# Expert layers: all weight units as three rounded products, their splits run across steps, four of 24 low parts made by GpSimd

## The chip, the cores and the metric

The kernel runs on one core of one Trainium2 chip. The metric is the time of one launch in device microseconds. A core has TensorE (PE, matrix products), VectorE (DVE), ScalarE (ACT), GpSimd (POOL) and SyncE (SP), which issues transfers. Each has its own queue and works it off in order; they meet at semaphores.

## The reference

One step of a hybrid decoder over 4096 prompt rows and 64 sample rows of width 1024. Attention, a gated linear mixer and memory attention come first; the change concerns only the last part, the mixture of experts. A router picks 4 of 32 experts for each row, and then

```python
def moe_block(xb, p):
    ...
    h = lax.ragged_dot(xb[tok], p['w1'], sizes) + p['b1'][eid_s]
    glu = jnp.minimum(h[:, 0::2], SWIGLU_LIMIT)
    lin = jnp.clip(h[:, 1::2], -SWIGLU_LIMIT, SWIGLU_LIMIT)
    act = glu * jax.nn.sigmoid(SWIGLU_ALPHA * glu) * (lin + 1.0)
    out = lax.ragged_dot(act, p['w2'], sizes) + p['b2'][eid_s]
    out = out * gates.reshape(-1)[order][:, None].astype(out.dtype)
    return jax.ops.segment_sum(out, tok, num_segments=xb.shape[0])
```

with w1 [1024, 2048] and w2 [1024, 1024] for each expert, all in f32.

## The kernel before

The program works through phases one after the other (projection, dilated attention, gated linear attention, sample attention, memory, mixing and routing, slots, experts). `slots` sorts the routed rows by expert into tiles of 128 rows, NTL = 162 of them, padded for the worst case; `te` holds each tile's expert, whether that expert is new, and whether the tile has rows.

`experts` takes one tile in each step. The second layer lags by one step: step t makes the first layer of tile t and the second layer of tile t - 1, so that the activation between them has time. `lagged` runs steps 0 and 1, then a loop over pairs of steps; a pair without rows takes the branch `idle`, which only moves the semaphores on. GpSimd's and SyncE's loops have no such branch.

A product in f32 can be made in two ways. Plain: f32 operands (L2788). Split: operand a is rounded to a_hi (type fp32r), the rest a_lo = a - a_hi is rounded too, and three products are summed in PSUM: hi x hi, hi x lo, lo x hi (`products`, L2776). The weights are split in units of [128, 1024]: ScalarE copies a unit to `w_hi` (L2600 for w1, L2608 for w2), VectorE subtracts to get `w_lo` (L2683, L2690); both are rings of six slots. Before the change three of the eight 128-row blocks of w1 are plain (NATIVE = 3) and five are split, which gives U1 = 10 units; w2 is split whole, 8 units. The input tile is turned by TensorE through PSUM (`t_ps`, L2764), and taken out by ScalarE as `xT` for the plain blocks (L2622) and `xT_hi` (L2624), with `xT_lo` by VectorE (L2695). The activation `lin` is turned in the same way to `aT_hi` (L2633) and `aT_lo` (L2703).

VectorE's queue in a step: six low parts, aT_lo, four low parts, six of w2, two additions h + b1 into `hb` (L2715), xT_lo, the last two low parts of w2, y = y_ps x gate + gated bias (L2723), then the activation: two minima (L2728, L2729), a product (L2731), after ScalarE's sigmoid (L2648) the last product (L2734). TensorE's queue: 12 plain products, the turn of `lin`, ten units, the turn of the next x, eight units of w2.

GpSimd gathers the rows of a later tile by an indirect transfer (L2547) and adds y to the output by another (L2556). ScalarE copies the row indices for both (`point`, L2613). SyncE loads the weights of a new expert, w1 in four chunks of 2 MB, w2 in four of 1 MB, each when its last reader before is done.

Of the kernel before, what the change touches and what calls it, by code (L numbers as in the profile page):

```python
# [2405 lines left out]
def experts(nc, XN, TBL, GT, TE, w1, b1, w2, b2, Y):  # L2406


    NATIVE = 3
    U1 = 2 * (KD - NATIVE)  # L2410
    RING = 6
    F32R = mybir.dt.float32r
    with ExitStack() as ctx:  # L2413
# [3 lines left out]
        te = ph.sb("te", [1, 3, NTL], I32)  # L2417
        gt = ph.sb("gt", [P, NTL])
        idx, to = ph.sb("idx", [P, 1], I32), ph.sb("to", [P, 1], I32)
# [5 lines left out]
        xT = ph.sb("xT", [P, NATIVE, P])  # L2425
        xT_hi, xT_lo = ph.sb("xT_hi", [P, KD - NATIVE, P], F32R), ph.sb("xT_lo", [P, KD - NATIVE, P], F32R)
# [28 lines left out]

        def lagged(eng, step, idle):

            eng.wait_ge(te_in, 16)
            step(at(eng, 0), True, False)
            step(at(eng, 1), True, True)  # L2460
            with eng.Fori(1, NTL // 2) as it:

                live = eng.value_load(te[0:1, 2, bass.ds(Pair(eng, it).value(2, -1), 1)], min_val=0, max_val=1)
                with eng.If(live):
                    pair = Pair(eng, it)
                    for k in range(2):
                        step(Turn(pair, k), True, True)
# [6 lines left out]
        def _(sp):  # L2474
            ph.grant(sp)
            sp.dma_start(te[:, :, :], TE.unsqueeze(0)).then_inc(te_in, 16)
# [52 lines left out]
            with sp.Fori(1, NTL // 2) as it:  # L2529
                pair = Pair(sp, it)  # L2530
                for k in range(2):
                    step(Turn(pair, k))

        @block.gpsimd
        def _(pool):
            make_identity(pool, ident)
            pool.memset(tbl[:, NTL:NTL + 2], 0)
            pool.dma_start(tbl[:, 0:NTL], TBL).then_inc(tbl_in, 16)  # L2538
# [11 lines left out]

            def add_rows(t):
# [14 lines left out]
            step(at(pool, 0), False)  # L2566
# [316 lines left out]
```

## Time and profile before

| | us |
|---|---|
| median of 3 runs | 10589.32 |
| lowest, highest | 10586.41, 10596.64 |
| the profiled execution, its own time | 10594.87 |
| its span | 10593.2 |
| PE busy | 9561.9 (90%) |
| DVE busy | 7239.2 (68%) |
| ACT busy | 4721.9 (45%) |
| POOL busy | 751.6 (7%) |

The span is the time from the first to the last instruction of the profiled execution. A busy share is a mean over all phases; the expert phase starts at about 4995 us and fills the rest. A stall is found in the chain of waits, which goes back from the last instruction to what released it each time. In rows of the timeline the first number is the start, the second the duration, "xN" means that N instructions of the same form were merged, and the bracket is the idle time of the engine before it with what ended it. An instruction's recorded duration includes time in which it is held up after its start.

### The profile page before, as it was taken

The numbers are of one execution on the slowest core, as the hardware profiler recorded it, in microseconds if no ns is written. First come the engines' busy times: TensorE is split into PE (matmuls) and PEld (weight loads), VectorE is DVE, ScalarE is ACT, GpSimd is POOL, SyncE is SP. The second block draws the span as 40 slices with busy tenths as digits, with TensorE's granted clock in tenths as the row PEclk, the third lists the DMA queues.
The fourth block names the chain that finished last, engine by engine and source line by source line (L and its number), as shares of the span: only waits on it lengthen the run. The fifth ranks groups of instructions, "written<-read, shape, count | busy, mean of one in ns | idle before, by whom it ended". The sixth has DMA issues, their size and how long they took to land.

```text
span 10593.2 us, 140697 instructions
## 1 busy us (share of the span) xinstructions
PE 9561.9 (90%) x42008; PEld 6899.1 (65%) x42009; DVE 7239.2 (68%) x10517; ACT 4721.9 (45%) x7253; POOL 751.6 (7%) x624
## 2 busy tenths in 40 slices
PE   6989978886576999975999999999999999999996
PEld 5767867875433555543777777777777777777774
DVE  4445446666723555635888888888888888888885
ACT  1223335562111111110666666666666666666663
POOL 0100000001000000000000000000000000000001
PEclk9999988887788999977999999999999999999998
DMA  7321133333333111111333424242433343333333
GB/s 279 126 79 74 72 106 96 99 113 101 120 122 107 66 64 66 60 48 46 99 88 129 135 83 136 82 135 83 134 93 126 117 137 101 117 101 117 101 117 85
DMA packets 286128, 1101.33 MB, mean 104 GB/s; under 512 B 42899, under 2 KB 53254, under 8 KB 246118
## 3 DMA queue, kind: packets, MB, share of 16 engines
q1 hardware_dynamic: 177606, 756.89, 20.0%
q0 software_dynamic: 54576, 196.54, 8.2%
q10 hardware_dynamic: 53872, 147.02, 3.8%
q8 instruction: 33, 0.54, 0.0%
q14 instruction: 41, 0.34, 0.0%
HBM read 2722.46 MB, written 288.92 MB: 284 GB/s over the span
## 4 chain that ended last, share of the span: by engine, by line
PE 52%; DMA 1%; issue 0%; ACT 0%; POOLq 0%; DVE 0%; POOL 0%; ACTq 0%; DVEq 0%
PE ex_hps L2776 19%; PE ex_yps L2776 15%; PE ex_hps L2788 15%; PE ex_tps L2764 2%; DMA out<-ex_y,ex_to 1%; DMA ex_xg<-x_rows,ex_idx 0%; ACT ex_to L2613 0%; DMA ex_gt<-slot_gates 0%; POOLq L2413 0%; DVE ex_y L2723 0%; POOL ex_tbl L2538 0%; ACT ex_xT_hi L2624 0%; POOLq L2568 0%; POOLq L2555 0%; ACTq L2613 0%
## 5 line engine op out<-in xcount | busy, mean ns | idle before, releaser
L2683 DVE TENSOR_TENSOR ex_w_lo<-ex_w,ex_w_hi 128x1024 fp32r<-128x1024 f32 x1500 | 1754.0, 1219 | 117.0 <-ACT ex_w_hi L2600 91.2
L2600 ACT ACTIVATE ex_w_hi<-ex_w 128x1024 fp32r<-128x1024 f32 x1500 | 1504.8, 1052 | 213.7 <-PE ex_hps L2776 190.1
L2788 PE MATMUL ex_hps<-ex_w,ex_xT 128*128 128x512 f32 x3600 | 1571.0, 593 | 2.2 <-ACT ex_xT_hi L2624 1.6
L2690 DVE TENSOR_TENSOR ex_w_lo<-ex_w,ex_w_hi 128x1024 fp32r<-128x1024 f32 x1192 | 1445.4, 1223 | 124.6 <-ACT ex_w_hi L2608 14.8
L2608 ACT ACTIVATE ex_w_hi<-ex_w 128x1024 fp32r<-128x1024 f32 x1192 | 1266.2, 1062 | 333.7 <-PE ex_hps L2776 271.0
L2788 PEld LDWEIGHTS ex_hps<-ex_w,ex_xT 128*128 128x128 f32 x3600 | 683.4, 190 | 805.1 <-issue 791.8
L2776 PE MATMUL ex_hps<-ex_w_hi,ex_xT_hi 128*128 128x512 f32 x3000 | 938.5, 394 | 0.0
L2776 PE MATMUL ex_hps<-ex_w_lo,ex_xT_hi 128*128 128x512 f32 x3000 | 927.2, 390 | 0.0
L2776 PE MATMUL ex_hps<-ex_w_hi,ex_xT_lo 128*128 128x512 f32 x3000 | 924.2, 389 | 0.0
L2776 PE MATMUL ex_yps<-ex_w_hi,ex_aT_hi 128*128 128x512 f32 x2384 | 747.5, 395 | 0.0
L2776 PE MATMUL ex_yps<-ex_w_hi,ex_aT_lo 128*128 128x512 f32 x2384 | 735.3, 390 | 0.0
L2776 PE MATMUL ex_yps<-ex_w_lo,ex_aT_hi 128*128 128x512 f32 x2384 | 735.2, 390 | 0.0
L2648 ACT ACTIVATE ex_hb<-ex_glu 128x1024 f32<-128x1024 f32 x150 | 176.2, 1175 | 1235.7 <-DVE ex_glu L2728 1235.7
L548 PE MATMUL p_zps<-p_w_hi,p_xT_hi 128*128 128x512 f32 x1584 | 639.3, 404 | 31.0 <-DVE p_w_lo L513 17.6
L2776 PEld LDWEIGHTS ex_hps<-ex_w_hi,ex_xT_lo 128*128 128x128 f32 x3000 | 563.1, 188 | 120.9
L2776 PEld LDWEIGHTS ex_hps<-ex_w_lo,ex_xT_hi 128*128 128x128 f32 x3000 | 563.0, 188 | 119.2
L2723 DVE SCALAR_TENSOR_TENSOR ex_y<-ex_yps,ex_gt,ex_b_gated 128x1024 f32<-128x1024 f32 x149 | 191.2, 1283 | 651.2 <-PE ex_yps L2776 651.2
L548 PE MATMUL p_zps<-p_w_lo,p_xT_hi 128*128 128x512 f32 x1584 | 625.4, 395 | 0.0
L548 PE MATMUL p_zps<-p_w_hi,p_xT_lo 128*128 128x512 f32 x1584 | 624.3, 394 | 0.0
L2776 PEld LDWEIGHTS ex_hps<-ex_w_hi,ex_xT_hi 128*128 128x128 f32 x3000 | 552.2, 188 | 106.1 <-issue 0.5
L694 ACT ACTIVATE dl_pr<-dl_sm,dl_ms 128x256 f32<-128x256 f32 (+1 forms) x768 | 363.0, 473 | 415.8 <-DVE dl_ms L747 415.8
L2776 PEld LDWEIGHTS ex_yps<-ex_w_hi,ex_aT_lo 128*128 128x128 f32 x2384 | 447.5, 188 | 94.5
(428 smaller groups left out, 14198.6 us busy)
## 6 DMA issues: line engine op xcount, KB each, us to landing
ex_w<-in_exp_w SPq DMA_DIRECT2D x648, 2048.0 KB
ex_w<-in_exp_w SPq DMA_DIRECT2D x644, 1024.0 KB
ex_b<-in_exp_b SPq DMA_DIRECT2D x162, 1024.0 KB
ex_b<-in_exp_b SPq DMA_DIRECT2D x161, 512.0 KB
dl_qkv<-z_rows SPq DMA_DIRECT2D x96, 512.0 KB
p_x<-in_x_prompt SPq DMA_DIRECT2D x64, 512.0 KB
out<-in_cache_swa_k SPq DMA_DIRECT2D x8, 4080.0 KB
out<-in_cache_swa_v SPq DMA_DIRECT2D x8, 4080.0 KB
```

What stands on the lines that cost most here:

```text
L548: ins = pe.matmul(z_ps[c][:, :], x[:, p, k, :], w[:, k, c * CH:(c + 1) * CH], start=(k == 0 and i == 0), stop=(k == KD - 1 and i == 2))
L694: ins = act.activation(pr[:, h, j, 0:w], sm[:, h, j, 0:w], ACT.Exp, bias=ms[:, p, a - AH:a - AH + 1], scale=SCALE, accum_out=ms[:, p, a:a ...
L2600: act.activation(w_hi[:, u % RING, :], unit1(u), ACT.Copy).then_inc(u1_hi, 1)
L2608: act.activation(w_hi[:, (U1 + k) % RING, :], w2_sb[:, k, :], ACT.Copy).then_inc(u2_hi, 1)
L2648: act.activation(hb[:, 0:2 * FF:2], glu[:, :], ACT.Sigmoid, scale=ALPHA).then_inc(sig_ready, 1)
L2683: dve.tensor_tensor(w_lo[:, u % RING, :], unit1(u), w_hi[:, u % RING, :], ALU.subtract).then_inc(u1_lo, 1)
L2690: dve.tensor_tensor(w_lo[:, (U1 + k) % RING, :], w2_sb[:, k, :], w_hi[:, (U1 + k) % RING, :], ALU.subtract).then_inc(u2_lo, 1)
L2723: dve.scalar_tensor_tensor(y[:, :], y_ps[:, :], gt[:, bass.ds(b.t, 1)], b2_gated[:, :], ALU.mult, ALU.add).then_inc(y_taken, 1)
L2764: ins = pe.transpose(t_ps[:, k * P:(k + 1) * P], src[:, k * P:(k + 1) * P], ident[:, :])
L2776: ins = pe.matmul(out[:, at_:at_ + 512], a[:, k, :], w[:, slot, c * 512:(c + 1) * 512], start=(n == 0 and i == 0), stop=(n == KD - 1 and i ...
L2788: ins = pe.matmul(h_ps[:, c * 512:(c + 1) * 512], xT[:, k, :], w1_sb[:, k, c * 512:(c + 1) * 512], start=(k == 0), stop=False, skip_group_ ...
```

## The change

All eight blocks of w1 are split now: U1 = 16 units, with w2's eight U = 24 in a step, numbered in one row. The plain products, `xT` and their semaphores are gone, xT_hi and xT_lo are 1024 columns wide. One count per purpose takes the place of one per layer: `hi_done`, `lo_by_dve`, `lo_by_pool`, `used`.

The splits run across steps: at the end of step t ScalarE makes the high parts 0 to 5 of tile t + 1, and VectorE its low parts 0 to 3, between the parts of the activation. GpSimd makes the low parts of the units 5, 10, 18 and 21 (BY_POOL); it does so in every step, with rows or without. The add of y to the output moves from one step after its first layer to two (`add_rows(t.prev.prev)`), behind GpSimd's low parts 5 and 10, and the gather goes behind 18 and 21. y itself is computed by VectorE as the last thing of the step. SyncE waits for TensorE's `used` before it loads a chunk anew, and the load of `te` waits for GpSimd's constants.

```diff
-    NATIVE = 3
-    U1 = 2 * (KD - NATIVE)
+    U1, U = 2 * KD, 3 * KD
     RING = 6
+    BY_POOL = (5, 10, 18, 21)
...
+            def lo(t, u):
+                pool.wait_ge(hi_done, t.of(U, u))
+                pool.tensor_tensor(w_lo[:, u % RING, :], source(u), w_hi[:, u % RING, :], ALU.subtract
+                                   ).then_inc(lo_by_pool, 1)
...
-            def step(t, before):
+            def step(t, before, two_before):
+                lo(t, 5)
+                lo(t, 10)
+                if two_before:
+                    add_rows(t.prev.prev)
+                if before:
+                    lo(t, 18)
+                    lo(t, 21)
+                else:
+                    pool.drain()
+                    pool.sem_inc(lo_by_pool, 2)
                 gather(t.next.next)
-                if before:
-                    add_rows(t.prev)
...
# ScalarE
+            def step(t, before):
                 b = t.prev
+                hi(t, range(RING, 11))
                 if before:
                     act.wait_ge(a_turned, b.now)
+                    wait(act, used, b.of(U, U - 1))
+                    act.activation(flat(aT_hi), t_ps[:, :], ACT.Copy).then_inc(aT_hi_ready, 1)
+                hi(t, range(11, U1))
                 if before:
+                    hi(t, range(U1, U1 + RING))
                 take_x(t.next)
                 point(idx, t.next.next, idx_ready)
                 if before:
+                    hi(t, range(U1 + RING, U))
                     gated_bias(b)
...
+                act.wait_ge(glu_ready, t.now)
+                act.activation(hb[:, 0:2 * FF:2], glu[:, :], ACT.Sigmoid, scale=ALPHA).then_inc(sig_ready, 1)
+                hi(t.next, range(0, RING - 1))
+                if before:
                     wait(act, y_added, b.added)
                     point(to, b, to_ready)
+                hi(t.next, range(RING - 1, RING))
...
# VectorE
+            def step(t, before):
                 b = t.prev
+                lo(t, range(4, 11))
                 if before:
                     dve.wait_ge(aT_hi_ready, b.now)
+                    dve.tensor_tensor(flat(aT_lo), t_ps[:, :], flat(aT_hi), ALU.subtract).then_inc(aT_ready, 1)
+                lo(t, range(11, U1))
                 if before:
+                    lo(t, range(U1, U1 + 5))
...
+                dve.wait_ge(used, t.of(U, U1 - 1))
+                for c in range(2):
+                    cols = slice(c * 1024, (c + 1) * 1024)
+                    ins = dve.tensor_tensor(hb[:, cols], h_ps[:, cols], b1_sb[:, cols], ALU.add)
+                ins.then_inc(h_taken, 1)
                 if before:
+                    lo(t, (U1 + 5,))
+                take_x(t.next)
+                dve.drain()
+                wait(dve, a_turned, t.back1)
+                dve.tensor_scalar(glu[:, :], hb[:, 0:2 * FF:2], LIMIT, None, ALU.min).then_inc(glu_ready, 1)
+                dve.tensor_scalar(lin[:, :], hb[:, 1:2 * FF:2], LIMIT, -LIMIT, ALU.min, ALU.max)
+                if before:
+                    lo(t, range(U1 + 6, U))
+                lo(t.next, range(0, 2))
+                dve.drain()
+                dve.scalar_tensor_tensor(lin[:, :], lin[:, :], 1.0, glu[:, :], ALU.add, ALU.mult)
+                lo(t.next, range(2, 3))
+                dve.drain()
+                dve.wait_ge(sig_ready, t.now)
+                dve.tensor_tensor(lin[:, :], lin[:, :], hb[:, 0:2 * FF:2], ALU.mult).then_inc(a_ready, 1)
+                lo(t.next, range(3, 4))
+                if before:
                     dve.wait_ge(b2_ready, b.now)
                     wait(dve, y_added, b.added)
+                    dve.wait_ge(used, t.of(U, U - 1))
                     dve.scalar_tensor_tensor(y[:, :], y_ps[:, :], gt[:, bass.ds(b.t, 1)], b2_gated[:, :], ALU.mult, ALU.add
                                              ).then_inc(y_taken, 1)
...
# TensorE
-            def step(t, this, before):
+            def step(t, before):
                 b = t.prev
+                pe.wait_ge(xT_ready, t.now)
+                wait(pe, h_taken, t.back1)
+                for u in range(0, RING):
+                    products(t, u)
                 if before:
                     pe.wait_ge(a_ready, b.now)
                     turn8(lin).then_inc(a_turned, 1)
+                for u in range(RING, U1):
+                    products(t, u)
                 if before:
                     pe.wait_ge(aT_ready, b.now)
                 turn_x(t.next)
                 if before:
                     wait(pe, y_taken, b.back1)
+                    for u in range(U1, U):
+                        products(t, u)
```

In `lo` of VectorE the units of BY_POOL are passed over. The branch `idle` of each engine moves the new semaphores by as much as the step would.

## Rows read from the trace of the kernel before

**Rows 1.** The page: span, busy time of each engine, GB/s in 40 slices.
```profile
span 10593.2 us, 140697 instructions
PE 9561.9 (90%) x42008; PEld 6899.1 (65%) x42009; DVE 7239.2 (68%) x10517; ACT 4721.9 (45%) x7253; POOL 751.6 (7%) x624
GB/s 279 126 79 74 72 106 96 99 113 101 120 122 107 66 64 66 60 48 46 99 88 129 135 83 136 82 135 83 134 93 126 117 137 101 117 101 117 101 117 85
```
**Rows 2.** Stretches: busy us of each engine (instructions), granted PE clock, DMA share, GB/s.
```profile
7600.00:8600.00 1000.00, 1000.00 (x4034) 721.06 (x4033) 831.83 (x740) 624.67 (x683) 83.29 (x55) 1.00 0.36 115
1800.00:2400.00 600.00, 525.37 (x3873) 470.31 (x3874) 389.45 (x479) 339.66 (x1199) 31.86 (x59) 0.86 0.34 105
```
**Rows 3.** Chain of waits in order of time, one step: start us, us, what.
```profile
8001.83 10.30 PE ex_hps L2788 x24
8012.13 0.87 PE ex_tps L2764 x8
8013.00 13.65 PE ex_hps L2776 x60
...
8027.53 10.91 PE ex_yps L2776 x48
8038.44 10.30 PE ex_hps L2788 x24
```
**Rows 4.** The page's groups by line: busy us, mean ns of one, idle before.
```profile
L2776 PE MATMUL ex_hps<-ex_w_lo,ex_xT_hi 128*128 128x512 f32 x3000 | 927.2, 390 | 0.0
L2723 DVE SCALAR_TENSOR_TENSOR ex_y<-ex_yps,ex_gt,ex_b_gated 128x1024 f32<-128x1024 f32 x149 | 191.2, 1283 | 651.2 <-PE ex_yps L2776 651.2
```
**Rows 5.** Timeline of one step, ScalarE: start us, us, line, what.
```profile
8005.57 5.79 ACT L2600 ACTIVATE ex_w_hi<-ex_w 128x1024 fp32r<-128x1024 f32 x6 [0.22 <-issue]
```
**Rows 6.** Timeline of one step, VectorE and one row of GpSimd.
```profile
8002.07 1.28 DVE L2723 SCALAR_TENSOR_TENSOR ex_y<-ex_yps,ex_gt,ex_b_gated 128x1024 f32<-128x1024 f32 x1 [4.34 <-PE ex_yps L2776]
8003.45 0.69 DVE L2728 TENSOR_SCALAR ex_glu<-ex_hb 128x1024 f32<-128x1024 f32 x1
8004.06 0.69 DVE L2729 TENSOR_SCALAR ex_lin<-ex_hb 128x1024 f32<-128x1024 f32 x1
8004.19 2.02 POOL L2556 DMA_INDIRECT out<-ex_y,ex_to  x1 [10.15 <-DVE ex_y L2723]
8004.82 1.23 DVE L2731 SCALAR_TENSOR_TENSOR ex_lin<-ex_lin,ex_glu 128x1024 f32<-128x1024 f32 x1
8006.12 1.24 DVE L2734 TENSOR_TENSOR ex_lin<-ex_lin,ex_hb 128x1024 f32<-128x1024 f32 x1
8007.73 6.90 DVE L2683 TENSOR_TENSOR ex_w_lo<-ex_w,ex_w_hi 128x1024 fp32r<-128x1024 f32 x6 [0.37 <-ACT ex_w_hi L2600]
8014.55 1.22 DVE L2703 TENSOR_TENSOR ex_aT_lo<-ex_tps,ex_aT_hi 128x1024 fp32r<-128x1024 f32 x1
...
8028.93 2.35 DVE L2715 TENSOR_TENSOR ex_hb<-ex_hps,ex_b 128x1024 f32<-128x1024 f32 x2
```
**Rows 7.** One line of the first phase, GpSimd: durations in ns, least, median, most.
```profile
L348 POOL TENSOR_TENSOR p_z<-p_z,p_qkg x33: 2340/2405/2416, 99.9 to 678.6; 128x1024 f32<-128x1024 f32 x33
```
**Rows 8.** Gated linear attention: timelines of GpSimd and VectorE, and line 1089's durations.
```profile
2465.24 0.69 DVE L1089 TENSOR_TENSOR gl_sc<-gl_st,gl_ec 128x512 f32<-128x512 f32 x1
2465.33 1.75 POOL L988 TENSOR_TENSOR gl_gr<-gl_zb,gl_gout 128x512 f32<-128x512 f32 x1 [0.95 <-DMA gl_zb<-z_rows]
2519.22 1.26 POOL L988 TENSOR_TENSOR gl_gr<-gl_zb,gl_gout 128x512 f32<-128x512 f32 x1 [9.24 <-DVE gl_ob L1078]
2519.30 1.74 DVE L1089 TENSOR_TENSOR gl_sc<-gl_st,gl_ec 128x512 f32<-128x512 f32 x1 [0.16 <-issue]
L1089 DVE TENSOR_TENSOR gl_sc<-gl_st,gl_ec x32: 685/1564/1740, 2465.2 to 2792.4; 128x512 f32<-128x512 f32 x32
```
**Rows 9.** Timeline of GpSimd in the idle steps at the end.
```profile
10508.58 1.59 POOL L2556 DMA_INDIRECT out<-ex_y,ex_to  x1 [3.70 <-ACT ex_to L2613]
10510.67 0.97 POOL L2547 DMA_INDIRECT ex_xg<-x_rows,ex_idx  x1 [0.50 <-issue]
10515.90 1.59 POOL L2556 DMA_INDIRECT out<-ex_y,ex_to  x1 [4.26 <-ACT ex_to L2613]
```

More of the change, by code:

```diff
@@ L2454, in wait, with source, low, freed @@
                 eng.wait_ge(sem, value)
+        def source(u):
+            return w1_sb[:, u // 2, u % 2 * D:(u % 2 + 1) * D] if u < U1 else w2_sb[:, u - U1, :]
+        def low(t, u):
+            if u in BY_POOL:
+                return lo_by_pool, t.of(len(BY_POOL), BY_POOL.index(u))
+            return lo_by_dve, t.of(U - len(BY_POOL), u - sum(x < u for x in BY_POOL))
+        def freed(eng, t, u):
+            wait(eng, used, t.of(U, u - RING) if u >= RING else t.prev.of(U, U + u - RING))
         def lagged(eng, step, idle):
             eng.wait_ge(te_in, 16)
-            step(at(eng, 0), True, False)
-            step(at(eng, 1), True, True)
+            step(at(eng, 0), False)
+            step(at(eng, 1), True)
             with eng.Fori(1, NTL // 2) as it:
@@ L2466, in lagged @@
                     for k in range(2):
-                        step(Turn(pair, k), True, True)
+                        step(Turn(pair, k), True)
                 with eng.Else():
@@ L2693, in take_x @@
-            def take_x(t):
-                dve.wait_ge(xv_ready, t.of(2, 1))
-                dve.tensor_tensor(flat[1], t_ps[:, NATIVE * P:KD * P], flat[0], ALU.subtract).then_inc(xT_ready, 1)
-            def step(t, this, before):
-                b = t.prev
-                if this:
-                    lo1(t, range(0, 6))
+                    if u not in BY_POOL:
+                        dve.wait_ge(hi_done, t.of(U, u))
+                        dve.tensor_tensor(w_lo[:, u % RING, :], source(u), w_hi[:, u % RING, :], ALU.subtract
+                                          ).then_inc(lo_by_dve, 1)
@@ L2769, in turn_x, with products @@
                 turn8(xg).then_inc(x_turned, 1)
-            def products(out, cols, k, hi, lo, slot, n):
+            def products(t, u):
+                out, cols, hi, lo = (h_ps, u % 2 * D, xT_hi, xT_lo) if u < U1 else (y_ps, 0, aT_hi, aT_lo)
+                k = u // 2 if u < U1 else u - U1
+                pe.wait_ge(*low(t, u))
                 for i, (a, w) in enumerate(((hi, w_hi), (hi, w_lo), (lo, w_hi))):
@@ L2808, in step @@
                     wait(pe, y_taken, b.back1)
-                    for k in range(KD):
-                        pe.wait_ge(u2_lo, b.of(8, k))
-                        ins = products(y_ps, 0, k, aT_hi, aT_lo, (U1 + k) % RING, k)
-                        ins.then_inc(u2_used if k < KD - 1 else y_ready, 1)
+                    for u in range(U1, U):
+                        products(t, u)
+                else:
+                    pe.wait_ge(used, t.of(U, U1 - 1))
+                    pe.sem_inc(used, KD)
             def idle(t):
```

225 lines of the change are left out of this document (73 added, 152 removed).

## The prediction

> **What bounds the kernel now.** The page comes first: TensorE is busy for 90% of the span, VectorE for 68% [rows 1]. That share is a mean over all phases, so the expert phase has to be read alone. The table of stretches gives for 1000 us in its middle PE 1000.00, DVE 831.83, ACT 624.67, POOL 83.29 and a granted clock of 1.00, which is the level of 2.4 GHz [rows 2]. TensorE never rests there. The chain of waits, in order of time, shows one step of that phase with nothing but TensorE in it: from 8001.83 to 8038.44, 36.6 us [rows 3]. It splits into 10.30 for the three plain f32 row blocks of w1, 13.65 for ten units of three rounded products, 10.91 for eight more, and two groups of eight transposes at 0.87. A unit (a [128, 1024] slice of weight) so costs 1.365 us, and a plain row block, which equals two units, 10.30 / 3 = 3.43. The second product groups of the page give the number of such steps: 3000 / 20 = 150 first layers and 149 second layers (the count of the y rows) [rows 4].
>
> **TensorE's part.** Three plain blocks go, six units come: -10.30 + 6 x 1.365 = -2.1 us. The new step has 24 x 1.365 + 2 x 0.87 = 34.5 us of TensorE work against 36.6. If nothing else were late, 149 x -2.1 = -313 us.
>
> **ScalarE's part.** Six high parts more, each 0.95 us from start to start (six in 5.79) [rows 5]. ScalarE is busy for 624.67 of 1000 us [rows 2], 22.9 of a step of 36.6; with 6 x 0.95 that is 28.6 of 34.5: it fits, and costs nothing. The high parts 0 to 5 now run in the step before, in time that the engine had spent waiting.
>
> **VectorE's part.** This is the step of the argument that decides, so I add up its new queue for one step, each piece from start to start in the timeline of one step [rows 6]:
> - A low part: six start at 8007.73 and the next instruction at 8014.55, so 6.82 / 6 = 1.137. There are 24 - 4 = 20 of them (18 before): 22.7.
> - aT_lo 1.14, and xT_lo now 1024 columns wide instead of 640, so the same: 2.3.
> - The two additions into hb: 2.35 - 0.08 = 2.3. (0.08 is by how much an instruction starts before the end of the last: 1.22 against 1.137.)
> - The two minima 0.61 each: 1.2. The product and the last product 1.15 each: 2.3. Three drains, 0.15 to 0.18 each (8004.06 + 0.61 to 8004.82; 8002.07 + 1.20 to 8003.45): 0.5. y: 1.2.
> Sum 32.5 us. Alone it would lie under TensorE's 34.5, 94% full.
>
> **GpSimd's part.** Four low parts per step. The nearest row is its TENSOR_TENSOR on 128x1024 f32, 2405 ns in the median of 33 [rows 7]; what it writes is f32 there and rounded f32 here, of the same size. Its own queue, 4 x 2.4 with 2.02 for the add to the output [rows 6] and 0.97 for the gather [rows 9], is 12.6 us of a step, far from a bound. What matters is what it does to VectorE. Before the change GpSimd has no elementwise instruction in this phase, so the price is taken from another phase, where both engines work on SBUF at once. There GpSimd multiplies from 2519.22 to 2520.48, and a VectorE tensor_tensor with both inputs in SBUF, started at 2519.30, takes 1.74 us instead of 0.69 and ends 0.56 after GpSimd's [rows 8]. The form takes 685 ns at the least and 1564 in the median of 32, so this is the habit, not an accident. The reverse stands beside it: GpSimd's instruction that starts at 2465.33 while VectorE's runs (2465.24 to 2465.93) takes 1.75 instead of 1.26 and ends 1.15 after VectorE's [rows 8]. So the two take turns, whole instructions at a time. Every low part reads w and w_hi, both in SBUF; so do the two products; the two minima stay in SBUF too, and I count them with the rest.
> One GpSimd low part then pushes VectorE's next one back by: GpSimd's 2.40 less the 0.11 of its start that passes before it has its turn (1.26 - 1.15), plus VectorE's 1.22 - 0.13, in place of 1.137, which is 2.25 us. It relieves VectorE of 1.137. Four of them: 9.0 us. New step of VectorE: 32.5 + 9.0 = 41.5 us, 4.9 more than the whole step of before. Without the help VectorE would have had 24 low parts, 32.5 + 4.5 = 37.0: the four moved parts cost it more than they save.
> The Trainium skill (SBUF — State Buffer, SBUF: two separate sides) calls the port pair that VectorE and GpSimd share "an exclusive lock", held for the full instruction, against VectorE operations with two SBUF inputs too. Taken to the letter, the full 2.40 us each time, the step would be 32.5 + 9.6 = 42.1 and the time about 11480; the rows let a little of both starts overlap, and I keep to them.
>
> **How much of this can hide.** VectorE's hb, aT_lo, xT_lo and y read PSUM, 5.8 us in all, and may run beside GpSimd. In the order of the queues, a GpSimd low part becomes ready when its high part is done, which is in the middle of a run of low parts for units 10 and 18; only unit 5 (near y) and unit 21 (near hb) have such a neighbour. At best that hides 1.2 + 2.3 = 3.5 us, a step of 38.0. At worst nothing. VectorE as the bound is the engine that is never idle, and GpSimd waits for a running low part to end and goes in between; I take nothing hidden. With TensorE late by then, its own 34.5 us have 7 us of slack.
>
> **Moved waits.** y is stored from the second step after, and the high parts of units 0 to 5 no longer open the step: this is what removes ScalarE's and VectorE's late start, and costs nothing while VectorE is the bound. A weight chunk is loaded when TensorE has used its last unit (`used`, 4j + 3), not when a low part is made; the first is wanted a whole step later. DMA is busy for 0.36 of this stretch [rows 2], so I cost it at nothing. If the cover were gone, one chunk of 2.1 MB at the page's best 279 GB/s [rows 1], 7.5 us, at each of 31 changes of expert would be 230 us at most.
>
> **The idle steps at the end.** 162 tiles less 150 leaves 12 steps without rows. Now they cost 7.3 us each, the beat of the adds to the output (10508.58, 10515.90) [rows 9]. GpSimd's new step has no branch for them: it makes its four low parts all the same. Then its queue is the beat: 4 x 2.4 + 1.59 + 0.97 = 12.2 us, or 15 if units 5 and 10 wait for the next step's handshakes. I take 13: 12 x 5.7 = +70 us.
>
> **The sum.** 149 x 4.9 = 730, and 70, on the profiled execution's 10594.9: 11395. That execution lies 5.5 us over the median 10589.3, so 11390.
>
> **Rivals.**
> *TensorE stays the bound, the two engines do not hinder each other.* For it: VectorE alone would have 32.5 of 34.5 us, and the rows of contention are of another phase and half the width. Against: 32 rows of the same kind of instruction. With 0.2 for handovers: 149 x -1.9 = -283, +70: 10375.
> *Half hidden.* GpSimd's parts fall beside VectorE's PSUM instructions. With units 5 and 21 hidden, 38.0 us: 10870. If all 5.8 us were hidden it would be 35.7, and 10525 with the idle steps; the order of the queues speaks against it. The steps come out as long as now (36.6 less 0.5, to make good the idle steps) only if 5.4 of the 5.8 us hide.
> *TensorE loses its clock.* This one ends above my range. Where TensorE is busy for 0.88 of a stretch the granted clock was 0.86 (1800 to 2400) [rows 2], and here it would be busy for 34.5 / 41.5 = 0.83, with waits of 2 to 3 us behind a GpSimd turn. If eight units a step ran at the 1.2 GHz level they would take 8 x 1.365 = 10.9 us more, 6.9 to 7 of which the slack takes: 45.4 a step, 11975. Against: single waits are short, and the work goes on at once after each.
> The skill's page on TensorE (TensorE: Matmul & The Clock Gate, The HAM clock gate) says that the default is throttled and activity releases it; by it a TensorE that waits in pieces could fall back, as in this last rival.
>
> **How the numbers follow.** The forecast (VectorE with GpSimd's turns, 38 to 43.7 us a step) gets 0.78; no hindrance 0.09; more than 3.5 us hidden 0.05; the clock 0.06; other delays above (a late gather, late weights) 0.02. The range is the forecast's: 38.0 gives 10870, and 43.7 with idle steps of 15 us gives 10589 + 1058 + 94 = 11740. A measurement of this kernel can tell about 0.2%. Faster: 0.09 and a part of the half-hidden case, 0.10. Within 0.2%: 0.02. Slower: 0.88.
>
> **What would show it.** In the profile after: VectorE close to 100% busy in the steps (blocked time counts as busy), TensorE near 83% there; low parts on VectorE in two sizes, 1.22 us and 3.4 us, four long per step; GpSimd's low parts at 2.4 us or, where they wait for VectorE, longer; TensorE waiting for w_lo. Idle steps at the end 12 us and more apart. Wrong would be: low parts on VectorE all at 1.22 beside GpSimd's (first rival); matmuls of 512 columns at twice their spacing (the clock). A step under 38 us would say that my order of turns is wrong.

## The result, and the profile after

The changed kernel takes 11047.1 us in the median of 4 runs against 10592.9 of the kernel before: a ratio of 1.043 (95% interval 1.0415 to 1.044), so 4.3% slower. The forecast was 11390, with a range of 10870 to 11740. The direction and the place were right. The size was not: 454 us came where 797 were forecast.

First the page of the changed kernel: its span, the busy times, and three groups (busy us, mean ns of one, idle before).

```profile
span 11032.6 us, 148836 instructions
PE 9456.3 (86%) x43808; PEld 7289.2 (66%) x43809; DVE 8126.3 (74%) x10823; ACT 5612.6 (51%) x8008; POOL 2625.7 (24%) x1271
...
L2688 DVE TENSOR_TENSOR ex_w_lo<-ex_w,ex_w_hi 128x1024 fp32r<-128x1024 f32 x2998 | 3766.9, 1309 | 196.8 <-ACT ex_w_hi L2609 189.1
L2564 POOL TENSOR_TENSOR ex_w_lo<-ex_w,ex_w_hi 128x1024 fp32r<-128x1024 f32 x646 | 1840.9, 2861 | 3601.7 <-ACT ex_w_hi L2609 3579.9
...
L2729 DVE TENSOR_TENSOR ex_lin<-ex_lin,ex_hb 128x1024 f32<-128x1024 f32 x150 | 483.2, 3222 | 19.1 <-issue 12.1
```

The last product of the activation (line 2729 now) takes 3222 ns in the mean, and took 1.24 us [rows 6]. It has the same operands. VectorE's low parts are up from 1219 to 1309 ns in the mean, and GpSimd's take 2861 ns where its nearest row of before gave 2405 [rows 7]. The table of stretches (columns as in [rows 2]) shows both sides at once:

```profile
7600.00:8600.00 1000.00, 920.17 (x4096) 745.54 (x4095) 926.72 (x743) 736.99 (x770) 376.44 (x154) 0.97 0.33 108
```

TensorE was busy for 1000 of 1000 us here [rows 2] and is now for 920. Its granted clock was 1.00 and is 0.97. But VectorE is not full either: 927. Neither is the bound all the time. Who waited for whom in the 148 steps is in the view of waits (who, for whom: us in total, times, longest wait):

```profile
PE ex_hps L2783 <- DVE ex_w_lo L2688: 419.9, 275, 2.8
PE ex_yps L2783 <- DVE ex_w_lo L2688: 37.9, 20, 2.0
DVE ex_w_lo L2688 <- ACT ex_w_hi L2609: 180.1, 147, 1.5
DVE ex_aT_lo L2700 <- ACT ex_aT_hi L2631: 156.8, 128, 3.4
```

TensorE waits 3.1 us a step, always for a low part of VectorE's and never for one of GpSimd's. VectorE waits 2.3 us a step for ScalarE, half of it for high parts and half for aT_hi.

Where the 439.4 us between the two spans lie can be told from the starts of y, one in each of 149 steps (5086.7 to 10855.3 now, 5073.4 to 10491.3 before):

```
                         before     after    difference
first y                  5073.4    5086.7      +13.3
148 steps                5417.9    5768.6     +350.7   (36.61 and 38.98 us each)
from the last y to end    101.9     177.3      +75.4
```

The step in the timeline of VectorE and GpSimd, in order of time (start us, us, what), answers to [rows 6]:

```profile
8003.48 1.22 DVE L2688 TENSOR_TENSOR ex_w_lo<-ex_w,ex_w_hi 128x1024 fp32r<-128x1024 f32 x1
8004.15 2.81 POOL L2564 TENSOR_TENSOR ex_w_lo<-ex_w,ex_w_hi 128x1024 fp32r<-128x1024 f32 x1 [7.96 <-ACT ex_w_hi L2609]
8004.87 3.18 DVE L2729 TENSOR_TENSOR ex_lin<-ex_lin,ex_hb 128x1024 f32<-128x1024 f32 x1 [0.17 <-issue]
8007.97 1.21 DVE L2688 TENSOR_TENSOR ex_w_lo<-ex_w,ex_w_hi 128x1024 fp32r<-128x1024 f32 x1
8009.11 1.27 DVE L2735 SCALAR_TENSOR_TENSOR ex_y<-ex_yps,ex_gt,ex_b_gated 128x1024 f32<-128x1024 f32 x1
8010.30 5.75 DVE L2688 TENSOR_TENSOR ex_w_lo<-ex_w,ex_w_hi 128x1024 fp32r<-128x1024 f32 x5
8014.38 3.95 POOL L2564 TENSOR_TENSOR ex_w_lo<-ex_w,ex_w_hi 128x1024 fp32r<-128x1024 f32 x1 [7.42 <-ACT ex_w_hi L2609]
8016.54 1.23 DVE L2700 TENSOR_TENSOR ex_aT_lo<-ex_tps,ex_aT_hi 128x1024 fp32r<-128x1024 f32 x1 [0.49 <-ACT ex_aT_hi L2631]
8017.68 8.55 DVE L2688 TENSOR_TENSOR ex_w_lo<-ex_w,ex_w_hi 128x1024 fp32r<-128x1024 f32 x7
8026.17 2.40 POOL L2564 TENSOR_TENSOR ex_w_lo<-ex_w,ex_w_hi 128x1024 fp32r<-128x1024 f32 x1 [5.29 <-ACT ex_w_hi L2609]
8027.47 3.32 DVE L2688 TENSOR_TENSOR ex_w_lo<-ex_w,ex_w_hi 128x1024 fp32r<-128x1024 f32 x2 [1.24 <-ACT ex_w_hi L2609]
8030.24 2.83 POOL L2564 TENSOR_TENSOR ex_w_lo<-ex_w,ex_w_hi 128x1024 fp32r<-128x1024 f32 x1 [1.67 <-ACT ex_w_hi L2609]
8030.71 2.34 DVE L2712 TENSOR_TENSOR ex_hb<-ex_hps,ex_b 128x1024 f32<-128x1024 f32 x2
8032.98 1.21 DVE L2693 TENSOR_TENSOR ex_xT_lo<-ex_tps,ex_xT_hi 128x1024 fp32r<-128x1024 f32 x1
```

GpSimd's four turns are four different things:
- Unit 5 comes in the pause of the drain before the last product. The turn runs from 8004.70 (the end of the low part) to 8006.96. The product starts at 8004.87 and ends 1.09 us after the turn. It lasts 3.18 instead of 1.23: 1.95 us.
- Unit 10 is asked for at 8014.38 and is here not let in when the running low part ends: VectorE goes on with the next one without a gap. The run ends at 8016.05, and GpSimd ends 2.28 after that, at 8018.33. Meanwhile aT_lo, which reads PSUM, passes unhindered in 1.23 us. Only the next low part waits: the seven take 8.55 for 6 x 1.137 + 1.22 = 8.04, 0.5 us.
- Unit 18 comes while VectorE waits 1.24 us for a high part. The pair after it takes 3.32 instead of 2.35: 1.0 us.
- Unit 21 lies beside the additions into hb, 2.34 us as before [rows 6] (2.35). It costs nothing.

Together 3.4 us, not 9.0. The rest of the step is waits. TensorE works for 35.0 of its 38.0 us and waits 2.9 us in two places, both for low parts that stand behind unit 5's turn; VectorE in turn waits 0.49 us for aT_hi and 1.24 us for a high part.

The Trainium skill (SBUF — State Buffer, SBUF: two separate sides) says that whoever starts first gets the shared pair "for the whole instruction" and the other is blocked. The trace agrees in how long a turn holds (2.26 to 2.28 us). In who gets it, it need not: by its recorded start GpSimd's unit 10 was there at 8014.38, ahead of VectorE's low part of 8014.85, and waited for it. That a PSUM reader is let past shows in aT_lo and hb.

The length of the 148 steps falls into families. Each step was taken as a stretch of its own in the table of stretches (one step of the second family kept 1.00, and the last of all, which runs into the idle steps, stands in the first):

```
step, us      steps   granted clock   PE busy   DVE busy
37.9 to 38.1    66      1.00            35.0      35.7
38.3 to 39.1    43      0.95 to 0.96    36.3      35.4
39.8 to 40.8    19      0.92            37.9      35.5
41.1 to 41.2    20      0.96 to 1.00    35.9      40.6
```

In the last family VectorE is full. One of its steps, in the rows that differ:

```profile
8126.88 7.95 DVE L2688 TENSOR_TENSOR ex_w_lo<-ex_w,ex_w_hi 128x1024 fp32r<-128x1024 f32 x5
8130.98 2.77 POOL L2564 TENSOR_TENSOR ex_w_lo<-ex_w,ex_w_hi 128x1024 fp32r<-128x1024 f32 x1 [7.43 <-ACT ex_w_hi L2609]
8144.07 6.52 DVE L2688 TENSOR_TENSOR ex_w_lo<-ex_w,ex_w_hi 128x1024 fp32r<-128x1024 f32 x2 [0.16 <-ACT ex_w_hi L2609]
```

The five low parts around unit 10 take 7.95 us instead of 5.75, so unit 10 got its turn in the middle of the run (2.2 us). VectorE then has no pause left, and the turns of the units 18 and 21 both fall on the pair (6.52 instead of 2.35, 4.2 us). With unit 5's 2.0 the turns cost 8.4 us. That is the step that I forecast (41.5). It is one in seven. In all 86 steps of the first and the last family GpSimd asks for unit 10 at the same moment, 5.27 to 5.31 us after y starts; it was held back in 66 of them and let in in 20. No wait in the trace tells the two apart.

In the second and the third family TensorE works at half its clock for a while, and is busy for 1.3 and 2.9 us more. The timeline of TensorE in one of them, and the table of stretches over the same time:

```profile
5351.52 0.61 PE L2783 MATMUL ex_hps<-ex_w_hi,ex_xT_lo 128*128 128x512 f32 x2
5354.46 0.73 PE L2783 MATMUL ex_hps<-ex_w_hi,ex_xT_hi 128*128 128x512 f32 x2 [2.32 <-DVE ex_w_lo L2688]
...
5356.78 1.22 PE L2783 MATMUL ex_hps<-ex_w_hi,ex_xT_hi 128*128 128x512 f32 x2 [0.62 <-DVE ex_w_lo L2688]
5357.80 1.05 PE L2783 MATMUL ex_hps<-ex_w_lo,ex_xT_hi 128*128 128x512 f32 x2
```

```profile
5352.00:5354.00 2.00, 0.13 (x1) 0.00 (x0) 2.00 (x2) 1.06 (x1) 0.18 (x1) 1.00 0.00 0
5354.00:5355.00 1.00, 0.54 (x2) 0.48 (x3) 1.00 (x2) 0.00 (x0) 0.00 (x0) 1.00 0.00 0
5355.00:5356.00 1.00, 1.00 (x5) 0.56 (x3) 1.00 (x2) 0.00 (x0) 0.00 (x0) 0.96 0.00 0
5356.00:5358.00 2.00, 1.38 (x4) 1.03 (x4) 2.00 (x3) 1.06 (x1) 0.00 (x0) 0.50 0.00 0
5358.00:5360.00 2.00, 2.00 (x7) 1.52 (x6) 2.00 (x2) 0.25 (x1) 0.00 (x0) 0.50 0.00 0
5362.00:5363.00 1.00, 1.00 (x7) 0.93 (x6) 0.00 (x0) 0.00 (x0) 1.00 (x1) 0.63 0.00 0
```

TensorE waits 2.32 us for a low part that stands behind the delayed product. It works on at 5354.46, and at about 5355.9 its granted clock falls to 0.50, the level of 1.2 GHz; the second wait, 0.62 us, starts only at 5356.16. The clock comes back at about 5362.7. In the steps of 38 us TensorE waited as long in the same places (2.20 and 0.67 us in one of them) and kept its clock. Each of the 64 falls before the last step comes in the long wait or between it and the next one, but what decides whether it comes is not to be read here.

At the end, GpSimd's timeline answers to [rows 9]:

```profile
10899.97 1.59 POOL L2572 DMA_INDIRECT out<-ex_y,ex_to  x1 [0.15 <-issue]
10901.03 5.20 POOL L2564 TENSOR_TENSOR ex_w_lo<-ex_w,ex_w_hi 128x1024 fp32r<-128x1024 f32 x2
10906.39 0.98 POOL L2558 DMA_INDIRECT ex_xg<-x_rows,ex_idx  x1 [0.16 <-issue]
10908.13 2.34 POOL L2564 TENSOR_TENSOR ex_w_lo<-ex_w,ex_w_hi 128x1024 fp32r<-128x1024 f32 x1 [0.75 <-ACTq L2668]
10911.49 2.34 POOL L2564 TENSOR_TENSOR ex_w_lo<-ex_w,ex_w_hi 128x1024 fp32r<-128x1024 f32 x1 [1.02 <-ACTq L2658]
10913.98 1.59 POOL L2572 DMA_INDIRECT out<-ex_y,ex_to  x1 [0.15 <-issue]
```

An idle step is 14.0 us long, with four low parts in it that nobody needs, where it was 7.3 [rows 9].

### The profile page after: what moved, and what is told of

Its sections match the earlier page's. It is cut to its first block, busy times and chain, and to the rows that moved or that the text cites. A ratio compares the mean times of both kernels' runs of the same rounds, so it can differ in the third digit from the quotient of the medians.

```text
span 11032.6 us, 148836 instructions
## 1 busy us (share of the span) xinstructions
PE 9456.3 (86%) x43808; PEld 7289.2 (66%) x43809; DVE 8126.3 (74%) x10823; ACT 5612.6 (51%) x8008; POOL 2625.7 (24%) x1271
## 4 chain that ended last, share of the span: by engine, by line
issue 40%; POOL 14%; POOLq 0%; PE 0%; DVE 0%; DVEq 0%; ACT 0%; SPq 0%; ACTq 0%; PEldq 0%; DMA 0%
POOL ex_w_lo L2564 9%; POOL out L2572 3%; POOL ex_xg L2558 2%; PE ex_hps L2783 0%; POOLq L2563 0%; POOLq L2592 0%; POOLq L2569 0%; POOLq L2556 0%; DVE ex_lin L2729 0%; DVE ex_w_lo L2688 0%; DVE ex_hb L2712 0%; ACT ex_w_hi L2609 0%; POOLq L2415 0%; DVE ex_lin L2725 0%; DVEq L2727 0%
## 5 line engine op out<-in xcount | busy, mean ns | idle before, releaser
L2609 ACT ACTIVATE ex_w_hi<-ex_w 128x1024 fp32r<-128x1024 f32 x3598 | 3707.0, 1057 | 1220.1 <-PE ex_hps L2783 1129.2
L2688 DVE TENSOR_TENSOR ex_w_lo<-ex_w,ex_w_hi 128x1024 fp32r<-128x1024 f32 x2998 | 3766.9, 1309 | 196.8 <-ACT ex_w_hi L2609 189.1
L2564 POOL TENSOR_TENSOR ex_w_lo<-ex_w,ex_w_hi 128x1024 fp32r<-128x1024 f32 x646 | 1840.9, 2861 | 3601.7 <-ACT ex_w_hi L2609 3579.9
L2783 PE MATMUL ex_hps<-ex_w_hi,ex_xT_hi 128*128 128x512 f32 x4800 | 1574.6, 410 | 436.9 <-DVE ex_w_lo L2688 436.4
L2783 PE MATMUL ex_hps<-ex_w_hi,ex_xT_lo 128*128 128x512 f32 x4800 | 1519.3, 398 | 0.0
L2783 PE MATMUL ex_hps<-ex_w_lo,ex_xT_hi 128*128 128x512 f32 x4800 | 1519.2, 398 | 0.0
L2783 PE MATMUL ex_yps<-ex_w_hi,ex_aT_hi 128*128 128x512 f32 x2384 | 751.5, 396 | 37.9 <-DVE ex_w_lo L2688 37.9
L2783 PEld LDWEIGHTS ex_yps<-ex_w_hi,ex_aT_hi 128*128 128x128 f32 x2384 | 435.4, 188 | 126.3 <-DVE ex_w_lo L2688 46.4
L2783 PEld LDWEIGHTS ex_yps<-ex_w_lo,ex_aT_hi 128*128 128x128 f32 x2384 | 448.4, 188 | 94.9
L2729 DVE TENSOR_TENSOR ex_lin<-ex_lin,ex_hb 128x1024 f32<-128x1024 f32 x150 | 483.2, 3222 | 19.1 <-issue 12.1
L2113 PE MATMUL mx_yps<-mx_wout,mx_catT 128*128 128x512 f32 x1056 | 465.4, 599 | 25.7 <-DVE mx_catT L1992 22.7
```

What stands on the lines that cost most here:

```text
L2113: ins = pe.matmul(out[:, c * 512:(c + 1) * 512], lhs[:, k, :], w[:, k, c * 512:(c + 1) * 512], start=(k == 0), stop=(k == n - 1))
L2564: pool.tensor_tensor(w_lo[:, u % RING, :], source(u), w_hi[:, u % RING, :], ALU.subtract).then_inc(lo_by_pool, 1)
L2609: act.activation(w_hi[:, u % RING, :], source(u), ACT.Copy).then_inc(hi_done, 1)
L2688: dve.tensor_tensor(w_lo[:, u % RING, :], source(u), w_hi[:, u % RING, :], ALU.subtract).then_inc(lo_by_dve, 1)
L2729: dve.tensor_tensor(lin[:, :], lin[:, :], hb[:, 0:2 * FF:2], ALU.mult).then_inc(a_ready, 1)
L2783: ins = pe.matmul(out[:, at_:at_ + 512], a[:, k, :], w[:, u % RING, c * 512:(c + 1) * 512], start=(k == 0 and i == 0), stop=(k == KD - 1 a ...
```

## The experiments

Theory: GpSimd and VectorE take turns at SBUF, and a step is VectorE's own queue, plus what the turns push it back, plus what it waits when TensorE is behind. Rivals: the order of the splits across steps and the ring of six slots make the step long; or TensorE waits for GpSimd's slow results; or it is the number of GpSimd's parts that counts, not their place.

All edits are to the changed kernel. `BY_POOL` names GpSimd's units; the rest of the code follows from it (with `BY_POOL` empty, TensorE's idle steps wait for VectorE's count instead of GpSimd's).

**All low parts on VectorE.**

```diff
-    BY_POOL = (5, 10, 18, 21)
+    BY_POOL = ()
```

> The changed kernel with all 24 low parts on VectorE, none on GpSimd. Theory (GpSimd and VectorE take turns at SBUF, and a turn costs VectorE about what it delays it by): VectorE's own queue is then 32.5 + 4 x 1.137 = 37.0 us a step with nothing pushed back, so the step is 37.0 to 37.6, all instructions of L2688 last 1.22 us, and the idle steps at the end fall back to about 7.3 us: 10593 + 149 x 0.6 + 13 (first y) = 10690, 10640 to 10780. That is below the changed kernel although VectorE has more to do. Rival (the long step comes from the order of the splits across steps and the six-slot ring, not from GpSimd): steps stay at 38 to 41 us or become longer by the 4.5 us of added work, 42 us, about 11400.

Measured: 10663.9 us, 1.0071 of the kernel before (1.0054 to 1.0087). The 148 steps lie at 37.04 us each. The sum had said 37.0. The stretch:

```profile
7600.00:8600.00 1000.00, 957.77 (x4321) 765.11 (x4320) 991.40 (x892) 770.68 (x810) 73.80 (x54) 1.00 0.35 113
```

VectorE is busy for 991 of 1000, and the clock is 1.00. Taking GpSimd's help away makes the kernel 383 us faster although VectorE has 4 x 1.137 us more to do in each step. The order of the splits alone does not make the step long. The run also shows what the rest of the change is worth: with VectorE at 37.04 the step is 0.4 us longer than before, since the 2.1 us that TensorE saves cannot be had.

**GpSimd's four parts left out.**

```diff
+                if isinstance(t.pair.it, int):
+                    pool.tensor_tensor(...).then_inc(lo_by_pool, 1)
+                else:
+                    pool.sem_inc(lo_by_pool, 1)
```

> The changed kernel with GpSimd's four low parts left out (after the first two steps GpSimd only waits for the high part and reports it as done; the products use what stands in the slot). VectorE still makes 20. Theory (turns at SBUF): with nothing to push VectorE back its 32.5 us lie under TensorE's 34.5, so the step is 34.5 to 35.0 us, granted clock 1.00, and idle steps 7.3 us: 10593 - 149 x 1.9 + 13 = 10320, 10290 to 10400. This less the changed kernel is the whole price of GpSimd's work. Rival (order and ring): the steps keep their length of 38 and more, above 10800.

Measured: 10416.3 us, 0.983 (0.9816 to 0.9849), steps of 35.25 us, clock 1.00. It is right in kind, 96 us over the expected time and 16 over the range that went with it.

```profile
7600.00:8600.00 1000.00, 986.04 (x4539) 811.89 (x4538) 922.50 (x823) 815.98 (x851) 88.70 (x57) 1.00 0.37 120
```

VectorE's share is 922.5 of 1000, which over 35.25 us is 32.5. My sum of its queue was 32.5 too, with 0.5 for drains in it, in which VectorE is not busy; so the two agree within 0.5. The step is 0.75 over TensorE's 34.5, as TensorE still waits for low parts near the activation and VectorE waits for high parts in the middle (1.49 us before the pair for units 19 and 20). GpSimd's work as a whole so costs 38.98 - 35.25 = 3.7 us a step.

**The same work on a private tile.** The part is reported as done at once, then GpSimd makes an instruction of the same size that nobody waits for.

```diff
+                    pool.sem_inc(lo_by_pool, 1)
+                    pool.drain()
+                    pool.tensor_tensor(own[:, :], own[:, :], own[:, :], ALU.subtract)
```

> The changed kernel with GpSimd's four low parts left out of the result as in the run without them (the part is reported as done at once after the high part), but with an instruction of the same kind and size in the same place, on a private tile that nobody waits for. Theory (the turns at SBUF are the price, not the wait for GpSimd's result): the time is near that of the changed kernel, 38 to 39 us a step and 12 to 13 us an idle step: 10593 + 148 x 2.0 + 13 + 70 = 10970, 10900 to 11080; L2729-like last product of the activation at 3.2 us instead of 1.23. Rival (TensorE waits for low parts that GpSimd delivers late): as without them, 35.25 us a step, 10416 to 10500.

Measured: 10834.3 us, 1.023 (1.0214 to 1.0246), steps of 37.29 us, clock 1.00, and 226 us from the last y to the end. The time lies between the two theories, 66 us under the range of the first. The steps are 2.0 us above those without GpSimd's work and 1.7 below those of the changed kernel. One pair of rows shows the turn with no result to wait for:

```profile
8067.82 1.98 POOL L2573 TENSOR_TENSOR ex_own<-ex_own 128x1024 f32<-128x1024 f32 x1 [8.67 <-ACT ex_w_hi L2618]
8068.14 2.74 DVE L2738 TENSOR_TENSOR ex_lin<-ex_lin,ex_hb 128x1024 f32<-128x1024 f32 x1
```

So turns alone, with no result to wait for, cost 2.0 us. The other 1.7 this run does not divide up: the private instruction is shorter (1.89 where it is undisturbed, for 2.34 to 2.40), so its turns are too (1.75 in the rows above, for 2.26); it falls at other moments, and the clock stayed at 1.00. That TensorE waits for GpSimd's results is no part of it as far as the waits of the changed kernel tell: none of them is put down to GpSimd. The expectation for the idle steps was wrong by 50 us, which stays open.

**Two parts in two places.**

```diff
-    BY_POOL = (5, 10, 18, 21)
+    BY_POOL = (10, 21)        # the other run: (5, 18)
```

> The changed kernel with only units 10 and 21 on GpSimd, which in the trace of the changed kernel push VectorE back by 0.5 and 0 us, since they run beside aT_lo and the additions into hb, that read PSUM. Theory (a turn costs only what it covers of VectorE's instructions with two inputs in SBUF): VectorE has 32.5 + 2 x 1.137 + 0.5 = 35.3 us, step 35.3 to 36.2; idle steps near 8 to 9 us: 10593 - 149 x 0.9 + 13 + 20 = 10490, 10440 to 10600. Rival (every GpSimd low part costs its full 2.25 us, wherever it lies): 34.8 + 4.5 = 39.3 us, about 11030.

> The changed kernel with only units 5 and 18 on GpSimd, which in the trace of the changed kernel push VectorE back by 1.9 and 1.0 us (behind the last product of the activation, and in a pair of low parts). As many low parts on each engine as with 10 and 21. Theory (place matters): VectorE has 34.8 + 2.9 = 37.7 us a step, 37 to 38.5, some 2.4 us more than with 10 and 21: about 10593 + 149 x 1.1 + 33 = 10790, 10720 to 10920. Rival (place does not matter, only the number): the same time as with 10 and 21, within 30 us.

Measured: 10545.8 us with 10 and 21, 0.9958 (0.9942 to 0.9975), steps of 35.86; 11098.4 us with 5 and 18, 1.048 (1.0463 to 1.0498), steps of 39.83. As many parts on each engine, and 553 us between them, where I had expected 300 (10790 less 10490). Place decides. The run with 5 and 18 lies 178 us over its range, the one with 10 and 21 inside its own. With 5 and 18 the step is 2.1 us above the account; two single runs below look into that. With 10 and 21 it closes: 34.8 of VectorE's own and, in the rows,

```profile
8022.12 6.89 DVE L2690 TENSOR_TENSOR ex_w_lo<-ex_w,ex_w_hi 128x1024 fp32r<-128x1024 f32 x6
8026.22 5.07 POOL L2565 TENSOR_TENSOR ex_w_lo<-ex_w,ex_w_hi 128x1024 fp32r<-128x1024 f32 x1 [16.06 <-ACT ex_w_hi L2611]
8028.92 1.22 DVE L2702 TENSOR_TENSOR ex_aT_lo<-ex_tps,ex_aT_hi 128x1024 fp32r<-128x1024 f32 x1
8030.06 12.54 DVE L2690 TENSOR_TENSOR ex_w_lo<-ex_w,ex_w_hi 128x1024 fp32r<-128x1024 f32 x10
```

1.09 us for unit 10, as ten low parts take 12.54 for 9 x 1.137 + 1.22 = 11.45. GpSimd had been held back for 2.8 us by a run of six low parts (8026.22 to 8029.01), and then ran beside aT_lo. 34.8 + 1.1 = 35.9.

**Three parts, without unit 5.** `BY_POOL = (10, 18, 21)`.

> Units 10, 18 and 21 on GpSimd, the changed kernel without unit 5. By the account of turns: VectorE 32.5 + 1.1, pushed back by 1.1 (unit 10) and 1.0 (unit 18): 35.7 us if it has no waits of its own, with some 0.5 to 1.0 of waits 36.2 to 36.7; granted clock 1.00, since the stall behind the last product of the activation comes from unit 5 alone: 10593 - 148 x 0.2 + 10 + 60 = 10630, 10560 to 10720. Against the changed kernel's 38.98 us a step this would put 2.3 us or more on unit 5. If instead the number of GpSimd's parts decides, the step lies between 35.9 (two) and 39.0 (four), near 37.4: about 10810.

Measured: 11050.3 us, 1.0433 (1.0417 to 1.0449), steps of 39.11 us. This expectation fell, and so did its rival (10810). The kernel is as slow as the changed one. The rows, first the nine low parts as one, then the two turns, with the two of the nine low parts that they hit:

```profile
8026.00 15.81 DVE L2690 TENSOR_TENSOR ex_w_lo<-ex_w,ex_w_hi 128x1024 fp32r<-128x1024 f32 x9
...
8033.96 3.42 POOL L2565 TENSOR_TENSOR ex_w_lo<-ex_w,ex_w_hi 128x1024 fp32r<-128x1024 f32 x1 [4.18 <-ACT ex_w_hi L2611]
8035.27 3.19 DVE L2690 TENSOR_TENSOR ex_w_lo<-ex_w,ex_w_hi 128x1024 fp32r<-128x1024 f32 x1
8038.03 2.69 POOL L2565 TENSOR_TENSOR ex_w_lo<-ex_w,ex_w_hi 128x1024 fp32r<-128x1024 f32 x1 [0.66 <-ACT ex_w_hi L2611]
8038.38 3.42 DVE L2690 TENSOR_TENSOR ex_w_lo<-ex_w,ex_w_hi 128x1024 fp32r<-128x1024 f32 x1
```

Here VectorE hardly ever waits in the middle of the step (0.2 us at most), so unit 18's turn no longer falls into a wait of its own. It is late enough that unit 21's turn comes before the additions into hb, not beside them. Each costs 2.0 to 2.2 us, and with unit 10's 1.1 the nine low parts between aT_lo and hb take 15.8 us for 8 x 1.137 + 1.22 = 10.3: 5.5. 33.6 + 5.5 = 39.1, what was measured. Reading a turn's price from one trace and carrying it to another order was the mistake: the price belongs to the moment, and the moment moves.

**One part each.** `BY_POOL = (5,)`, `(18,)`, and `(21,)` with the branch described next.

> Only unit 5 on GpSimd. By the account VectorE has 32.5 + 3 x 1.137 = 35.9 us and its last product of the activation is pushed back by 1.95 us: 37.9 us a step, VectorE busy for 99% of it. As many parts on GpSimd as with unit 21 alone (35.9 us a step): the difference is the place. If place did not matter, 35.9.

> Only unit 18 on GpSimd. By the account VectorE has 35.9 us and one low part is pushed back by 1.0 (it pauses there anyway) to 2.25 us (it does not pause): 36.9 to 38.2 us a step. If the place did not matter, 35.9. With units 5 and 18 together the step is 39.83, 2.1 more than the account of both (37.7); if the sum of the two excesses over 35.9 here gives 3.9, the turns explain it alone, if it gives some 3, the rest is VectorE waiting for ScalarE's parts behind a late TensorE, which only the pair shows.

Measured, one execution each: 10985.9 us with unit 5, steps of 39.14; 10832.4 with unit 18, steps of 38.10, clock 1.00. Unit 18 closes to a tenth: 35.9 + 2.2, the price of a VectorE that never pauses. Unit 5 does not: its shortest steps are 38.3 for the account's 37.9, and in 94 of 148 the granted clock is below 1.00 (0.89 to 0.96), with steps up to 41. Over the 35.9 that VectorE has of its own, unit 5 costs 3.2 and unit 18 2.2; the pair costs 5.0 over its 34.8. So the pair comes near the sum of its members (5.4), but not by their turns. In all 148 steps of the pair unit 18's turn lengthens a low part by 0.95 us, not by the 2.2 that it costs alone, and unit 5's the product by 2.0: the account of 2.9 stands. The missing 2.1 are for the most part waits of VectorE, 1.2 to 1.5 us for a high part ahead of the pair that unit 18's turn hits, and 2.2 us for aT_hi in 25 steps, in which TensorE had lost its clock.

**Two parts, and no low parts in idle steps.**

```diff
+                with pool.If(live):
+                    ...step(Turn(pair, k), True, True)
+                with pool.Else():
+                    ...
+                        pool.wait_ge(hi_done, t.of(U, U1))
+                        pool.sem_inc(lo_by_pool, len(BY_POOL))
+                        add_rows(t.prev.prev)
+                        gather(t.next.next)
```

> Units 10 and 21 on GpSimd, and a branch for GpSimd in steps without rows, where it makes no low part. The steps stay at the 35.86 us of the run with 10 and 21; the end after the last y, 149.7 us there, falls towards the 97.7 us of the run with GpSimd idle: 10546 - 40 to 50 = 10500, 10485 to 10525, about 0.9% below the kernel before. If the idle steps' beat came from something else than GpSimd's low parts, it stays at 10546.

> Only unit 21 on GpSimd (beside the additions into hb), with the branch for idle steps. By the account of turns VectorE has 32.5 + 3 x 1.137 = 35.9 us and is pushed back by 0: 35.9 us a step, no different from 10 and 21, where the part for unit 10 saves 1.14 and costs 1.08. Expected 10500, 10485 to 10530. If the second part helped after all, 36.5 us a step or more and above 10590.

Measured: 10501.3 us with 10 and 21, 0.9912 (0.9898 to 0.9925); 10505.0 with 21 alone, 0.9918 (0.9903 to 0.9933), steps of 35.89. From the last y to the end it is 108.8 us with 10 and 21, instead of 149.7. Both came as expected, and both beat the kernel before by 0.8 to 0.9%. The second part on GpSimd is worth nothing that can be measured: the two intervals overlap.

The account over all runs, in us a step. Own is VectorE's queue as the prediction summed it, turns is read from lengthened rows, the rest is the difference. The row for 21 is of the run with the branch, those for 18 and for 5 of one execution each:

```
GpSimd's units    step    own    turns   rest    clock below 1.00
none             37.04   37.0    0       0       no
21               35.89   35.9    0       0       no
10, 21           35.86   34.8    1.1     0       no
18               38.10   35.9    2.2     0       no
10, 18, 21       39.11   33.6    5.5     0       in 64 steps, at no cost
5                39.14   35.9    2.0     1.2     in 94 steps
5, 18            39.83   34.8    2.9     2.1     in 99 steps
5, 10, 18, 21    38.98   32.5    3.9     2.6     in 65 steps
left out         35.25   32.5    0       2.7     no
```

For the changed kernel, 3.9 is the mean of 148 steps: 3.4 in the first family, 3.0 in the second and the third, 8.4 in the last.

## Why the prediction was right or wrong, point by point

- *What bounds the kernel before, 36.6 us of TensorE.* It stood: 36.61 in the mean of 148 steps.
- *VectorE's new queue, 32.5 us, and 37.0 without help.* Right. The run with everything on VectorE gave 37.04, the run with the parts left out 32.5 busy (without the drains).
- *GpSimd and VectorE take turns in the expert phase too.* Right. Line 2729 went from 1.24 to 3.2 us. The length of a turn, which I had taken from rows of half the width [rows 8], was right within 0.05 us, and the full price (2.25 forecast) is what unit 18 alone costs (2.2).
- *Four turns at 9.0 us, nothing hidden.* This is the step that failed, in its size: 3.4 us in the usual step, 8.4 in 20 of 148, 3.9 in the mean. I had written that GpSimd waits for a running low part and goes in between. For unit 10 it did so in 20 steps. In 66 it was held back over a whole low part until VectorE paused, and in the other 62 it was asked for only in the last low part before the pause; so its turn fell beside aT_lo or into the wait ahead of it; unit 21's fell beside hb; unit 18's in part into a wait. The rival "half hidden" had a step of 38.0 us and 10870 at best. The usual step has that length by luck: the rival had 5.5 us of turns and no wait, with unit 5 beside y; the step has 3.4 of turns and 2.1 of waits, and unit 5 hit the product in front of y.
- *VectorE as the bound is never idle.* Wrong for this order, and it worked against the first error: 2.6 us of a step in the mean are neither VectorE's own work nor turns. By the same sum, with the turns and no waits, the step would be 32.5 + 3.9 = 36.4 us, no longer than before, and most of the loss would be gone. So the forecast owes its direction and part of its size to luck: waits that it had put at nothing stand in for turns that did not come. Behind unit 5's turn TensorE waits about 2.9 us; later VectorE waits 1.1 us in the mean for aT_hi, which comes late because TensorE turns `lin` late, and 1.2 us for high parts, which wait for slots that a late TensorE has not freed. This chain is read from the rows; no run changed the ring, so that its part in it is argued and not shown.
- *TensorE loses its clock.* I gave it 0.06 as a case of its own and 585 us. It came as a part: the clock fell in 65 of 148 steps, and the steps of the second family are 0.3 to 1.1, those of the third 1.8 to 2.8 us longer than 38.0. If all of that is the clock's, it is some 0.5 us in the mean, 80 us of the 454. A fall came in every run with unit 5's low part on GpSimd, and with 10, 18 and 21, where VectorE sets the pace: there in 64 steps, behind a wait of 1.9 us for a low part, and at no cost. It did not come with unit 18 alone, on the private tile or without GpSimd's parts. By the Trainium skill (TensorE: Matmul & The Clock Gate, The HAM clock gate) activity releases the throttle; the trace agrees in that the clock went to 0.50 behind a wait of 2.32 us and came back while TensorE worked on.
- *Idle steps, +70 us.* Right: +75.4, 14.0 us each for my 13.
- *Moved waits at nothing.* y as the last thing of the step puts the first y 13.3 us later. I had not counted it. The weights cost nothing that shows: DMA's share is 0.2 to 0.4 in the mean of each family of steps.

## What to carry to other kernels

Here, work given from VectorE to GpSimd was a relief only where GpSimd's instruction lay beside one of VectorE's that reads PSUM (unit 21: 35.9 us a step for 37.0). Against an instruction of VectorE's with both inputs in SBUF, the turn (2.26 us for 128x1024) costs twice the low part that it saves (1.137); where VectorE was waiting anyway it cost 1.0, about what it saves, but no run has that case by itself. Price such a turn by its neighbours, and recheck after each change of the order, for the price moves with the order. Look also at what waits behind the delayed instruction: unit 5 alone took 2.0 us in its turn and 1.2 more in what came of it. An engine without a branch for empty steps makes them as long as its own queue: 14.0 us here for 7.3.

## What the runs showed of the hardware

- GpSimd's turn can be held back over a run of VectorE instructions that follow each other without a gap: for 2.8 us in the run with 10 and 21, over the rest of one low part and two whole ones. A pause of VectorE of 0.15 us for a semaphore (8035.12 to 8035.27, three parts) went with GpSimd getting in. That is not the whole rule: in the same step GpSimd, asking at 8038.03, got in ahead of a low part that started at 8038.38, 0.08 before the end of the last, with no gap. And in the changed kernel unit 10, asked for at the same moment of the step in the first and the last family, was held back in 66 steps and let in in 20. What decides there stays open.
- VectorE's instructions with one input in PSUM and one in SBUF run beside GpSimd's tensor_tensor without any lengthening: the pair of hb takes 2.34 us beside a turn for 2.35 before, aT_lo 1.23 for 1.22. xT_lo lay beside one in 31 steps of the run on the private tile and took its usual 1.21; y hardly ever did.
